# Attention values of an encoder layer: two heads' weights, split in high and low, move over stationary split values

**Profiler page.** The page is one execution under the profiler, slowest core; times in us unless marked ns, Lnnn a source line. Parts: engine busy times, 40 slices in busy tenths (PEclk is TensorE's granted clock), DMA queues, the critical chain, the costliest instruction groups (busy, mean ns, idle before and its releaser), DMA issues.

```text
span 1032.2 us, 13344 instructions
## 1 busy us (share of the span) xinstructions
PE 1018.5 (99%) x5063; PEld 860.5 (83%) x5063; DVE 413.7 (40%) x568; ACT 361.4 (35%) x577; POOL 449.3 (44%) x299
## 2 busy tenths in 40 slices
PE   8999999999999999999999999999999999999997
PEld 7988888888888887888898988898888888888886
DVE  4443343443101073186647586543434434410103
ACT  6322222222223164447566564532222222222321
POOL 3444444444444444837344333334444444344440
PEclk9999999999999999999999999999999999999999
DMA  8333333332433234422210123222333333323312
GB/s 237 93 101 102 95 92 98 102 100 84 133 111 100 86 94 105 114 70 84 62 42 22 52 80 105 82 83 84 98 102 100 92 93 102 102 88 117 102 42 82
DMA packets 136476, 96.26 MB, mean 93 GB/s; under 512 B 11586, under 2 KB 120403, under 8 KB 136436
## 3 DMA queue, kind: packets, MB, share of 16 engines
q1 hardware_dynamic: 136256, 95.70, 31.1%
q10 hardware_dynamic: 180, 0.02, 0.0%
HBM read 93.27 MB, written 2.10 MB: 92 GB/s over the span
## 4 chain that ended last, share of the span: by engine, by line
PE 91%; DVE 5%; issue 1%; ACT 1%; DMA 1%; POOL 0%; DVEq 0%; SPq 0%; ACTq 0%
PE ps L911 18%; PE ps L913 18%; PE ps L912 18%; PE ps L919 9%; PE ps L920 9%; PE ps L918 9%; PE ps L1087 2%; PE ps L1200 1%; PE ps L936 1%; DVE W L1493 1%; PE ps L1187 1%; PE ps L1174 1%; DVE SD L1508 1%; DMA X<-x 1%; DVE YB L1370 1%
## 5 line engine op out<-in xcount | busy, mean ns | idle before, releaser
L442 POOL TENSOR_TENSOR WL<-raw,WH 128x1024 fp32r<-128x1024 f32 x132 | 317.1, 2404 | 421.4 <-ACT WH L521 421.4
L911 PE MATMUL ps<-XH,WH 128*128 128x512 f32 (+1 forms) x944 | 355.6, 377 | 0.1
L913 PE MATMUL ps<-XH,WL 128*128 128x512 f32 (+1 forms) x944 | 354.3, 375 | 0.0
L912 PE MATMUL ps<-XL,WH 128*128 128x512 f32 (+1 forms) x944 | 354.3, 375 | 0.0
L521 ACT ACTIVATE WH<-raw 128x1024 fp32r<-128x1024 f32 x162 | 171.0, 1056 | 318.6 <-PE ps L913 167.6
L913 PEld LDWEIGHTS ps<-XH,WL 128*128 128x128 f32 x944 | 178.0, 189 | 32.1
L911 PEld LDWEIGHTS ps<-XH,WH 128*128 128x128 f32 x944 | 178.2, 189 | 31.0 <-issue 0.5
L912 PEld LDWEIGHTS ps<-XL,WH 128*128 128x128 f32 x944 | 178.1, 189 | 30.5
L918 PE MATMUL ps<-WH,hh 128*128 128x512 f32 x352 | 137.1, 389 | 0.0
L920 PE MATMUL ps<-WL,hh 128*128 128x512 f32 x352 | 137.0, 389 | 0.0
L919 PE MATMUL ps<-WH,hl 128*128 128x512 f32 x352 | 136.9, 389 | 0.0
(11 more groups left out here) (177 smaller groups left out, 849.4 us busy)
## 6 DMA issues: line engine op xcount, KB each, us to landing
raw<-ffn_w_gate SPq DMA_DIRECT2D x44, 512.0 KB, 3.9
raw<-ffn_w_up SPq DMA_DIRECT2D x44, 512.0 KB, 3.9
raw<-ffn_w_down SPq DMA_DIRECT2D x44, 512.0 KB, 3.8
raw<-w_in SPq DMA_DIRECT2D x22, 512.0 KB, 4.0
raw<-w_out SPq DMA_DIRECT2D x8, 512.0 KB, 3.3
X<-x SPq DMA_DIRECT2D x4, 512.0 KB, 7.7
raw<-w_in SPq DMA_DIRECT2D x8, 256.0 KB, 3.6
out<-X SPq DMA_DIRECT2D x8, 256.0 KB, 2.0
```

The costliest lines, as they stand in the source:

```text
L442: pool.tensor_tensor(low, raw[:, s, :], high.bitcast(fp32), ALU.subtract).then_inc(lo_done, 1)
L911: nc.tensor.matmul(dst, WH[:, s, w], xh, start=first, stop=False)
L912: nc.tensor.matmul(dst, WH[:, s, w], xl, start=False, stop=False)
L913: return nc.tensor.matmul(dst, WL[:, s, w], xh, start=False, stop=last)
```

**Timings so far.**

| what | value |
|---|---|
| time, median of 3 runs | 1032.99 us (1032.89 to 1034.73) |
| time of the profiled execution | 1034.0 us |
| its span | 1032.2 us |
| TensorE busy in the span | 1018.5 us (99%) |
| VectorE, ScalarE, GpSimd busy | 413.7, 361.4, 449.3 us (40%, 35%, 44%) |
| granted TensorE clock, mean | 0.999 |

**Task.**

```python
def one_block(args):          # a block of 128 queries against 2 or 3 blocks of 128 keys
    qn, kn, vn, mn = args
    s = jnp.einsum('bqhgd,bkhd->bhgqk', qn, kn).astype(jnp.float32) * scale
    s = jnp.where(mn, s, NEG_INF)
    m = jnp.maximum(jnp.max(s, axis=-1, keepdims=True), sink_f)
    p = jnp.exp(s - m)
    p = p / (jnp.sum(p, axis=-1, keepdims=True) + jnp.exp(sink_f - m))
    return jnp.einsum('bhgqk,bkhd->bqhgd', p.astype(vn.dtype), vn)
...
x = x + 0.5 * rmsnorm(swiglu(rmsnorm(x, pre1), ...), post1)
h = hybrid_mixer(rmsnorm(x, mix_pre_norm), w_in, ...)   # concat(rmsnorm(attention), hgrn2) @ w_out
x = x + rmsnorm(h, mix_post_norm)
x = x + 0.5 * rmsnorm(swiglu(rmsnorm(x, pre2), ...), post2)
```

**Change tried.** The attention values are stored as fp32r in a high and a low half beside each other, 128 stationary columns for one key and value head. The turned softmax weights are split too: ScalarE writes the high part (PTH), VectorE the low part (PTL), two heads side by side. One value product takes two heads that share a key and value head: for each key tile the 128 value columns are stationary and 256 columns of high weights, then 256 of low weights, move over them, so that high by high, high by low, low by high and low by low are all summed. The result is turned (rows are value dimensions): rows 0 to 63 from the high values, rows 64 to 127 from the low ones. ScalarE copies the lower 64 rows to SBUF, VectorE adds the halves into a tile of 128x128 (two heads), TensorE transposes it into bank 7, and ScalarE puts it into the attention output. Heads are taken in their own order rather than alternating between the two key and value heads. The scaling by the softmax sum and the squares behind it come some beats later, and for the last block after the loop. To make room the ring of weight tiles (S) has two entries instead of three, and the mask table holds one chunk that is broadcast over the four.

```diff
@@ -29,9 +29,10 @@
 C_Q, C_K, C_V = 0, 512, 640
 C_HQ, C_HFF, C_HFB, C_HI, C_HG = 768, 1280, 1792, 2304, 2816
 ITEMS = TT * HQ
+PAIRS = ITEMS // 2
 BEATS = 11 * NH
 ATT_BEAT = 8
-SRING = 3
+SRING = 2
 K_F, K_B, Q_F, Q_B = range(4)
 
 
...
@@ -280,9 +286,12 @@
 
         TURN_BEAT, HIGH_BEAT, ROOT_BEAT = 42, 43, 37
 
-        def copied_count(i):
-
-            return i // 2 + 1
+        def turn_beat(p):
+
+            k = ATT_BEAT + 2 * p + 5
+            return k if k % 11 else k + 1
+
+        TURNS = {turn_beat(p): p for p in range(PAIRS)}
 
         def chunk(c):
...
@@ -786,22 +797,47 @@
                     act.wait_ge(e_ready, b + 1)
                     nc.scalar.activation(e8[b % 2], e8[b % 2], ACT.Exp).then_inc(s_soft, 1)
 
-            def copy_weights(i):
+            def high_weights(i):
 
                 act.wait_ge(pt_ready, i + 1)
                 if i >= 2:
-                    act.wait_ge(att_pv_done, i - 1)
+                    act.wait_ge(att_pv_done, i // 2)
                 else:
                     act.wait_ge(rope_summed, len(TURNED))
-                w = slice(0, keys_at(i // HQ)[1] * P)
-                nc.scalar.activation(PT[:, i % 2, w], ps[3][:, w], ACT.Copy).then_inc((pt_even, pt_odd)[i % 2], 1)
+                nk = keys_at(i // HQ)[1]
+                nc.scalar.activation(PTH[:, 0:nk, i % 2, :], ps[3][:, 0:nk * P].rearrange("p (c q) -> p c q", c=nk), ACT.Copy)\
+                    .then_inc(pt_high, 1)
+
+            def lower_half(p):
+
+                act.wait_ge(att_pv_done, p + 1)
+                if p:
+                    act.wait_ge(att_summed, p)
+                else:
+                    act.wait_ge(rope_summed, len(TURNED))
+                nc.scalar.activation(VLOW, ps[6][DH:P, 0:2 * P], ACT.Copy).then_inc(att_lower, 1)
+
+            def take_pair(p):
+
+                act.wait_ge(att_turned, p + 1)
+                b, n = divmod(p, HQ // 2)
+                if b == 2 and not n:
+                    act.wait_ge(tree_ready, 8 * 2 + 8)
+                nc.scalar.activation(AT[b][:, chunk(n)], BC[:, 0:P], ACT.Copy).then_inc(att_taken, 1)
+
+            def high_values():
+
+                act.wait_ge(va_turned, 1)
+                nc.scalar.activation(VA[:, :, :, 0, :], BC[:, :].rearrange("p (c s d) -> p c s d", c=TT, s=HKV), ACT.Copy).then_inc(va_high, 1)
 
             def square_att(c):
 
                 act.wait_ge(att_copied, c + 1)
                 if c == TT - 1:
                     act.wait_ge(out_gate_ready, NH)
-                square(AT[3] if c == 2 else SQX[:, 0, :], AT[c], 1.0, ass[:, c:c + 1], "a", c)
+                if c == 2:
+                    act.wait_ge(osq, 3)
+                square(SQX[:, 1 if c == 2 else 0, :], AT[c], 1.0, ass[:, c:c + 1], "a", c)
 
             def root_att(c):
...
@@ -832,14 +868,20 @@
                 h, g = divmod(k, 11)
                 i = item_at(k)
                 if att_item(i - 2):
-                    copy_weights(i - 2)
+                    high_weights(i - 2)
                 if g < 7:
                     mix_keys(h, g)
                 elif g >= 8:
                     copy_scores(h, g)
+                if k - 1 in TURNS:
+                    take_pair(TURNS[k - 1])
+                if not i % 2 and att_item(i - 4):
+                    lower_half((i - 4) // 2)
                 for n in MADE[k - 3]:
                     if n in TURNED:
                         high_turned(n)
+                    elif MIXU[n][0] == "v":
+                        high_values()
                 ahead(MIX + min(at + 3, MIX_UNITS + 3))
                 if k == ATT_BEAT - 2:
                     preload(ACT.Exp)
@@ -861,8 +903,9 @@
                         copy_unit(n)
                 if h and not g:
                     take_values(h - 1)
-                if att_item(i - 4) and (i - 4) % HQ == HQ - 1:
-                    square_att((i - 4) // HQ)
+                if att_item(i - 7) and (i - 7) % HQ == HQ - 1:
+                    square_att((i - 7) // HQ)
+            take_pair(PAIRS - 1)
             high_o(0)
             preload(ACT.Sqrt)
...
@@ -1110,11 +1154,12 @@
                 if h:
                     pe.wait_ge(o_copied, h)
                     pe.wait_ge(o_squared, h)
+                    pe.wait_ge(att_taken, len([k for k in TURNS if k < 11 * (h + 1)]))
                 for t in range(TT):
                     ahead = t < 2
                     nc.tensor.matmul(BC[:, chunk(t)], SD[:, h % 2, chunk(t)], V[:, t, chunk(h)], start=True, stop=False)
-                    nc.tensor.matmul(BC[:, chunk(t)], SX[:, 0, chunk(t ^ 1)], V[:, t ^ 1, chunk(h)], start=False, stop=False)
...
@@ -1163,7 +1208,7 @@
 
                 b, n = divmod(i, HQ)
                 k0, nk = keys_at(b)
-                j, kv = n // 2, n % 2
+                kv, j = divmod(n, G)
                 if i:
                     pe.wait_ge(s_max, i)
...
@@ -1180,26 +1225,38 @@
                 nk = keys_at(i // HQ)[1]
                 pe.wait_ge(s_exp, i + 1)
                 if i:
-                    pe.wait_ge((pt_even, pt_odd)[(i - 1) % 2], copied_count(i - 1))
+                    pe.wait_ge(pt_low, i)
                 else:
                     pe.wait_ge(rope_done, len(TURNED))
                 for c in range(nk):
                     mm = nc.tensor.transpose(ps[3][:, chunk(c)], S[:, i % SRING, chunk(c)], ident[:, :])
                 mm.then_inc(pt_ready, 1)
 
-            def att_values(i):
-
-                b, n = divmod(i, HQ)
+            def att_values(p):
+
+                b, n = divmod(2 * p, HQ)
                 k0, nk = keys_at(b)
-                pe.wait_ge((pt_even, pt_odd)[i % 2], copied_count(i))
-                j, kv = n // 2, n % 2
-                if b and not n:
-                    pe.wait_ge(att_copied, b)
-                head = kv * G + j
+                pe.wait_ge(pt_low, 2 * p + 2)
+                if p:
+                    pe.wait_ge(att_summed, p)
+                else:
+                    pe.wait_ge(va_ready, 1)
                 for c in range(nk):
-                    mm = nc.tensor.matmul(ps[6][:, head * DH:(head + 1) * DH], PT[:, i % 2, chunk(c)],
-                                          VA[:, k0 + c, kv * DH:(kv + 1) * DH], start=not c, stop=c == nk - 1)
+                    v = VA[:, k0 + c, n // G, :, :].rearrange("p a d -> p (a d)")
+                    nc.tensor.matmul(ps[6][:, 0:2 * P], v, PTH[:, c, :, :].rearrange("p i q -> p (i q)"), start=not c, stop=False)
+                    mm = nc.tensor.matmul(ps[6][:, 0:2 * P], v, PTL[:, c, :, :].rearrange("p i q -> p (i q)"),
+                                          start=False, stop=c == nk - 1)
                 mm.then_inc(att_pv_done, 1)
+
+            def turn_values(p):
+
+                pe.wait_ge(att_summed, p + 1)
+                h = (turn_beat(p) - 1) // 11
+                pe.wait_ge(o_squared, h)
+                pe.wait_ge(o_copied, h)
+                if p:
+                    pe.wait_ge(att_taken, p)
+                nc.tensor.transpose(BC[:, 0:P], OT[:, :], ident[:, :]).then_inc(att_turned, 1)
 
             def turn_att(c):
...
@@ -1276,14 +1333,16 @@
                 for n in MADE[k - 2]:
                     if MIXU[n][0] == "v":
                         turn_unit(n)
+                if k in TURNS:
+                    turn_values(TURNS[k])
                 for n, p in BEAT[k]:
                     part(n, p)
                 if k and not k % 11:
                     values(k // 11 - 1)
                 if att_item(i - 1):
                     att_turn(i - 1)
-                if att_item(i - 2):
-                    att_values(i - 2)
+                if i % 2 and att_item(i - 3):
+                    att_values((i - 3) // 2)
                 if k == TURN_BEAT:
                     turn_att(0)
...
@@ -1505,7 +1564,8 @@
 
                 half = 1 << lv
                 dve.wait_ge(scores_masked, 8 * h + 1 + lv)
-                nc.vector.copy_predicated(SD[:, h % 2, :].rearrange("p (b s j) -> p s b j", s=2, j=half), masks[:, lv, :],
+                nc.vector.copy_predicated(SD[:, h % 2, :].rearrange("p (b s j) -> p s b j", s=2, j=half),
+                                          masks[:, lv, :, :].unsqueeze(2).broadcast_to([P, 2, TT, P // 2]),
                                           ps[4 + (11 * h + 1 + lv) % 2][:, :]).then_inc(scores_masked, 1)
 
...
@@ -1545,6 +1601,29 @@
                         ins = nc.vector.tensor_tensor(KK[other, kv, 1, :], bank[own, :], high, ALU.subtract)
                 ins.then_inc(rope_done, 1)
 
+            def low_values():
+
+                dve.wait_ge(va_high, 1)
+                nc.vector.tensor_tensor(VA[:, :, :, 1, :], BC[:, :].rearrange("p (c s d) -> p c s d", c=TT, s=HKV),
+                                        VA[:, :, :, 0, :].bitcast(fp32), ALU.subtract).then_inc(va_ready, 1)
+
+            def low_weights(i):
+
+                dve.wait_ge(pt_high, i + 1)
+                if i >= 2:
```

(90 more changed lines are left out.)

**Estimate beforehand.** TensorE was taken to bound the attention stage, busy 146.8 of 150 us. Saving and waits summed as -4 + 4.5 + 1.6 = +2 us, giving 1035.0 us, range 1029.0 to 1041.0.

**Effect.** Slower: a run takes 1.4% more time than it did.

The changed kernel takes 1047.44 us, median of 4 runs (1047.0 to 1048.91), against 1032.94 us before: 14.5 us slower, ratio 1.014, 95% interval 1.0128 to 1.0153. The profiled execution has a span of 1047.1 us.

A forecast was written before the change was run, and what follows sets the result against it.

The forecast's parts named there:

- TensorE's saving: Attention stage: value products fall from 16.6 to 9.6 us, sixteen returning transposes cost 3 us, net saving about 4 us.
- The subtraction's own price: VectorE making the low weights from PSUM: 512 columns take about 0.69 us, so 384 an estimated 0.52 us.
- The waits: Transposes wait for the previous head's low part: 0.35 to 0.4 us in about 14 short tree beats, 4.5 us.
- the beats behind the tree: VectorE does two multiplications (0.84 and 1.10 us) first, so the wait is nearer 0.8 us, twice: 1.6 us.
- The place of the wait: In the attention beats, the next transposes wait for the previous head's low part, which VectorE makes after the predicated copy.
- The sums of the halves: On VectorE, an estimated 0.4 us a pair, eating what the waits would give back; no term in the sum.
- The other side: Subtraction slips into VectorE's 53 idle us of 150, waits under 0.1 us a beat: 1029 us; faster by over 0.2%: 0.3.

**Why the prediction was right in direction and wrong in size.**

The main cause of the 14.5 us is the operations that the change puts on VectorE inside the attention beats: 15.7 us of subtractions for the low weights and 8.9 us of sums of the halves. Without the subtractions the kernel took 1035.39 us instead of 1047.44, without the sums 1042.41, without both 1031.28, which is 1.6 us faster than before. The subtraction alone, added to the kernel before, cost 12.4 us (1045.42 us). Most of the loss arises in the beats of the tree: together they lasted 96.8 us instead of 86.5.

**TensorE's saving was sized about right.** Forecast: 7 us of products, 3 us given back for the transposes, 4 net. Two heads' products took 0.79 us against 1.24 with three key tiles. TensorE was busy 1018.5 us before, and 1013.7, 1013.6 and 1011.2 us in the kernels without the subtraction, without the sums and without both, which have the same products and transposes as the changed one: 4.8 to 7.3 us less. In the changed kernel itself it was busy 1016.1 us. The saving was outweighed.

**The subtraction's own price was nearly right.** Forecast 0.52 us for 384 columns; the sixteen of this size took 0.56 in the mean.

**The waits were mis-sized, and this is the step that failed.** The prediction laid one added subtraction into one beat of the kernel before, found the transposes 0.35 to 0.4 us late in 14 short beats, added 1.6 us for the beats behind the tree, and came to about 6 us. In the trace TensorE waited 14.8 us for the subtraction: 16 times before transposes, 13.1 us, 0.8 us in the mean and up to 1.8 us each, and once before a value product, 1.7 us. Its whole idle time rose by 17.3 us. Two of the longest waits, 1.56 and 1.82 us, are in beats where VectorE itself had first waited 1.33 and 1.52 us for ScalarE's copy; two more, 1.33 and 1.12 us, follow multiplications that took 1.83 and 1.23 us instead of 0.69. The beat of the kernel before that the prediction read shows neither.

**The place of the wait did not matter.** The prediction, and my first theory after the result, put the loss on the transposes that wait for the previous head's low part. When they no longer waited for it, and only the value product did, the kernel took 1048.66 us and TensorE waited in other places. With a subtraction of constants in its place, which waits for no copy, it took 1043.98 us when the transposes waited for it and 1044.81 when they did not: no difference.

**The sums of the halves were left out of the sum.** They were named as eating what the waits would give back, with no term. Taking them away gave 4.1 to 5.0 us. VectorE's wait for ScalarE's copy of the lower half (5.4 us) went with them, so this price is that of both.

**A loop between two queues was not seen.** VectorE's subtraction waits for ScalarE's copy, behind it stands the score reduction, for which ScalarE's exponential waits, and behind that, after the projections' activations, stands the next copy. The wait for the copy was worth 3.9 us (1048.66 us with it, 1044.81 without, the subtraction reading SBUF in both), or 2.0 to 5.0 us between runs of equal mean clock. Moved forward in VectorE's beat, the same work took 1051.97 us, and VectorE stood 39.6 us for ScalarE's copy instead of 13.7; part of these 4.5 us goes with a lower mean clock (0.992 to 0.996 against 0.998 to 0.999). About 9 of the subtraction's 12 us are thus work and the rest this loop; the split is taken from subtractions that read SBUF and took 597 to 614 ns instead of 490, so it is good to a few us only.

**The other side.** The prediction's rival was that the subtraction slips into VectorE's 53 us of idle time. In the beats of the tree VectorE did have 20.8 us of idle time, more than the 17.2 us that came in, and yet only 6.8 us of it were used. The trace shows where it stood: 16.0 of the 20.8 us came right before a multiplication that waits for TensorE's product of the tree. Only behind this product come that multiplication, the copy by mask, the added operations and the score reduction, and TensorE waits for what follows from them. Idle time of this kind is the engine's turn in a sequence that alternates with TensorE, and an operation added behind the wait makes the sequence longer. That this is why it was not used fits the trace; no run tested it alone.

**What stays open.** Without subtraction and sums TensorE was busy 7.3 us less than before, but the kernel was only 1.6 us faster: TensorE's idle time was 18.7 us against 13.7. No run says which of the remaining hand-offs makes these 5 us.

A part of the stretching is contention. A multiplication of the growth took 0.69 us at 557.47 us in the kernel before; in the changed kernel one took 1.83 us while a GpSimd operation ran beside it. Timeline of the changed kernel:

```profile
554.31 1.30 POOL L478 TENSOR_TENSOR W<-Qh,Fg 128x512 f32<-128x512 f32 x1 [13.87 <-ACT Fg L706]
554.33 1.83 DVE L1552 TENSOR_TENSOR W<-W,GT 128x512 f32<-128x512 f32 x1 [1.18 <-PE ps L1131]
```

The Trainium skill (SBUF — State Buffer, "Who interferes with whom") says that a VectorE instruction with two SBUF inputs contends with a GpSimd instruction that reads SBUF; the trace agrees, 1.83 against 0.69 us. The kernel before has such slow multiplications too, up to 1.77 us: all multiplications of the growth from 470 to 640 us took 40.9 us before and 43.3 after, so 2.4 us came in. How much of the 14.5 us that makes was not tried.

After the last wait for the subtraction TensorE's granted clock was 0.62 and then 0.52 (622 to 626 us), where the kernel before shows 1.00: the level went from 2.4 to 1.2 GHz after TensorE had been busy 2.01 of the 4 us from 618 to 622 and idle for 1.71 us up to 622.78. In the changed kernel:

```profile
620.00:622.00 2.00, 1.07 (x10) 0.83 (x8) 1.83 (x4) 1.39 (x3) 0.00 (x0) 1.00 0.80 260
622.00:624.00 2.00, 1.22 (x5) 1.22 (x6) 1.69 (x5) 0.54 (x1) 1.38 (x2) 0.62 0.01 2
624.00:626.00 2.00, 2.00 (x11) 1.70 (x10) 0.00 (x0) 1.08 (x3) 1.46 (x3) 0.52 0.00 0
```

The two missing shares come to at most 1.7 us (0.38 and 0.48 of 2 us each). They follow the waits in time and add to their price.

**What to carry to other kernels.**

Price work that moves to a second engine inside one period of the loop, and not by that engine's share of the span: VectorE was 40% busy before and 42% after, but 76% and 86% in the beats where most of the loss arose. Idle time there is not free time as such. Look at what ends it: where the engine waits for the bottleneck engine's result, and the bottleneck engine waits in turn for what comes behind, an added operation lengthens the period even though the engine has idle time left. Then taking one wait away only moves the idle time to another. Before an instruction of one in-order queue is made to wait for another engine, look for the instruction behind it that the other engine waits for in turn.
